# Sliding-window scores in a hybrid decoder layer: query norms applied ahead of the transposes, mask and row maximum in one VectorE operation, five instruction queues reordered

## The chip, the cores and the metric

The kernel runs on all eight cores of one Trainium2 chip. Each core takes 256 of the 2048 tokens (two tiles of 128), plus the 128 tokens before them for the sliding window; no core talks to another. The metric is the device time of the slowest core in microseconds (us).

## The reference, cut to what matters

One decoder layer: a mixer of three parallel head groups, then a SwiGLU feed-forward network (FFN).

```
proj = rms_norm(x) @ w_in                      # q_a k_a v_a | c_h c_b c_c | q_m
q_a, k_a = rms_norm per head                   # 8 query heads, 2 kv heads, head_dim 64
scores = q_a . k_a / 8 + alibi bias, masked to the 128 keys before     # own and previous block: 256 keys
probs  = softmax([scores, sink]);  attn = probs @ v_a
conv   = c_b * conv3(c_c * c_h)
mem    = softmax(rms_norm(q_m) . k_m / 8) @ v_m        # 4 heads, 256 memory tokens
x = x + [rms_norm(attn), rms_norm(conv), rms_norm(mem)] @ w_out
x = x + (silu(xn @ w_gate) * (xn @ w_up)) @ w_down,  xn = rms_norm(x)
```

The root mean square of each query head is a number for each token and head. A row maximum is subtracted ahead of the exponential.

## The kernel before, in words

All matrix products with weights run on TensorE in three passes (`three_passes`, L154 to L156): weights and activations are split into a high and a low part, and high x high, high x low and low x high are summed. Weights come in 46 pieces of 128x2048 f32. SyncE's queue loads a piece, ScalarE rounds it (`high`, L812), VectorE subtracts (`low`, L1126); there are 4 buffers for the loaded piece and 3 for each half. A `high(i)` waits until TensorE is done with piece i-3, a load of piece i until `low(i-4)` is done.

There is no loop that schedules the mixer. The order of the instructions of every engine is written out by hand, one call after another, and semaphores tie the engines together. Each of the 8 PSUM banks has a fixed list of users (`bank_uses`), so a user waits until the one before it in its bank is read.

The part that is changed is the attention. Scores are made in 12 units of two heads: `scores(a, b)` makes units a and b, units 0 to 3 are the window heads of token tile 0, 4 to 7 those of tile 1, 8 to 11 the memory heads. What follows a window unit, engine by engine:

- `turn_q(t)` (TensorE): four 128x128 transposes (L395) of the queries of tile t. `take_qT(t)` (ScalarE, L884) brings them to SBUF, with the gain.
- `scores` (TensorE, L540), 128 queries x 256 keys for each head.
- `maxima(j)` (VectorE): for each head one operation multiplies the scores by the query's 1/rms and adds the mask (L1210), then one reduction takes the row maxima of both heads (L1215), and a short one compares them with the sink (L1216).
- `exps(j)` (ScalarE, L922), `invert(j)` (VectorE, reciprocal of the sum, L1231), `scale_probs(j)` (ScalarE, L933), `turn_probs(j)` (TensorE, L551), `take_pT(j)` (ScalarE, L944), and `window_values(t)` (TensorE, L565).

The queries' 1/rms is made so: `take_q` and `square_q` (ScalarE, L871 and L876), `q_means` (VectorE, L1158 and L1155), `roots("q")` (ScalarE, a logarithm and an exponential, L851 and L852), `refine("q")` (GpSimd, one Newton step of four short operations, L161 to L164). GpSimd also multiplies the keys by their norms (`norm_heads`, L1479), for the window's keys ahead of `turn_k` and for the memory's keys ahead of `turn_km` (TensorE, L505). It folds squares (`fold`, L1487) for `mean_squares` (TensorE, L592), whose result VectorE (`group_means`, L1184), ScalarE (`roots`) and GpSimd (`refine`) turn into the norm that `add` (VectorE, L1291) uses. It puts the sinks back into the probabilities' last column (`reset_sinks`, L1495); `exps(4)` to `exps(7)` wait for one each.

Between these, TensorE has the projections: `project_mem` (24 of its passes with 512 columns for each k), `conv_channels` (six calls of 24 passes with 256 or 258 columns), and the output projection `out_conv`, `out_attn`, `out_mem` (6, 12 and 6 passes with 512 columns). `window_values` and the memory's `memory_values` (L578) multiply by the values.

Of the kernel before, what the change touches and what calls it, by code (L numbers as in the profile page):

```python
# [9 lines left out]
ALU = mybir.AluOpType  # L10
# [235 lines left out]
def build(nc, d, out):  # L246
    with ExitStack() as ctx:
        def sem(name):
            return ctx.enter_context(nc.semaphore(name))
# [21 lines left out]
        s.k_normed, s.km_normed = sem("k_normed"), sem("km_normed")  # L271
# [56 lines left out]
        def own(slot):  # L328
            return slice(slot * P, (slot + 1) * P)

        with nc.Block() as block:
# [54 lines left out]
            def _(pe):  # L386
# [96 lines left out]
                def turn_q(t):  # L483
                    U[f"q{t + 1}"].wait_read(pe)
                    use = U[f"qT{t}"]
                    use.wait_free(pe)
                    turn(use, 0, m.proj[:, t, :])
# [234 lines left out]
                turn_q(0)  # L722
                project_mem(4, 0)
                turn_mq()
                turn_k()
                rstd_row()
                project_mem(4, 1)
                conv_toks, own_toks = slice(P - HIST, SLOTS * P), slice(P, SLOTS * P)

                scores(0, 1)  # L730
                project_mem(5, 0)
                project_mem(5, 1)
                scores(2, 3)
# [70 lines left out]
            def _(act):  # L804
# [229 lines left out]
                exps(0)  # L1034
                exps(1)
                scale_probs(0)
                take_kv(1)
                high(8)
                take_qT(1)
                exps(2)  # L1040
                square_km()
                exps(3)
                high(9)
                scale_probs(1)
# [8 lines left out]
                take_turned("kmT", m.kmT[:, :, :], m.cols[:, MKG:MKG + 1])  # L1053
                scale_probs(4)
                take_pT(2)
                take_pT(3)
                exps(6)
                scale_probs(5)
                split_conv()
                split_mix("pv0", range(0, 4), 0)  # L1060
                exps(7)
                roots("conv")
                scale_probs(6)
                take_pT(4)
                take_pT(5)
                scale_probs(7)
# [3 lines left out]
                exps(8)  # L1070
                exps(9)
                scale_probs(8)
                scale_probs(9)
                split_mix("pv1", range(0, 4), 1)
                exps(10)
                take_pT(8)
                exps(11)
                scale_probs(10)
                take_pT(9)
                high(12)  # L1080
                scale_probs(11)
                roots("attn0")
                roots("attn1")
                split_mix("mpv0", range(6, 8), 0)
                take_pT(10)
                take_pT(11)
                high(13)
# [6 lines left out]
                high(15)  # L1094
# [8 lines left out]
                square_y(1).then_inc(s.squared, 1)  # L1103
                roots("y")
# [15 lines left out]
            def _(dve):  # L1120
# [72 lines left out]
                def maxima(j):  # L1193
                    t, u = ORDER[j]
                    use = U[f"s{j}"]
                    use.wait_full(dve)
                    if j == 0:
                        dve.wait_ge(s.mask_in, 16)
                        dve.wait_ge(s.newton_done, root("q"))
                        dve.wait_ge(s.prepared, 1)  # L1200
                    h = unit_slots(u)
                    at = t * Q_HEADS + unit_block(u, 0)
                    if t:

                        U[f"p{attention_unit(t - 1, u)}"].wait_full(dve)
                    if u < WINDOW_UNITS:
                        for n in range(2):
                            r = m.r["q"][:, t * Q_HEADS + unit_block(u, n):t * Q_HEADS + unit_block(u, n) + 1]
                            mask = m.mask[:, h + n, 0:3:2, :] if t == 0 else m.mask[:, h + n, 1:3, :]
                            last = dve.scalar_tensor_tensor(out=m.pr[:, h + n, 0:KEYS].rearrange("p (b k) -> p b k", b=2),  # L1210
                                                            in0=use[:, n * KEYS:(n + 1) * KEYS].rearrange("p (b k) -> p b k", b=2),
                                                            scalar=r, in1=mask, op0=ALU.mult, op1=ALU.add)
# [166 lines left out]
                low(6)  # L1379
                invert(0)  # L1380
                low(7)
                maxima(2)
                maxima(3)
                invert(1)
                invert(2)
                low(8)
                km_means()
                invert(3)
                maxima(4)
                gate(0)  # L1390
# [12 lines left out]
                low_mix("pv0", range(0, 4), 0, "attn0")  # L1403
                invert(7)
                maxima(8)
                maxima(9)
                add("conv", 0, 0, None)
                add("conv", 1, 0, None)
                add("conv", 0, 1, None)
                group_means("attn0")  # L1410
                low(10)
                invert(8)
                add("conv", 1, 1, None)
                invert(9)
                low(11)
                maxima(10)
                low_mix("pv1", range(0, 4), 1, "attn1")
                maxima(11)
                group_means("attn1")
                invert(10)  # L1420
                invert(11)
                low(12)
                low_mix("mpv0", range(6, 8), 0, "mem0")
                add("attn", 0, 0, "conv")
                add("attn", 1, 0, "conv")
                add("attn", 0, 1, "conv")
                group_means("mem0")
                low(13)
# [38 lines left out]
            def _(pool):  # L1467
# [43 lines left out]
                refine("q")  # L1511
                refine("xm")
# [91 lines left out]
```

## Time and profile before

| what | us |
|---|---|
| median of 3 runs | 312.5 (312.13 to 313.34) |
| the profiled execution | 312.23 |
| its span, slowest core (core 1) | 310.1 |
| spans of all cores | 308.5 to 310.1 |
| TensorE busy | 299.3 (97% of the span) |
| VectorE, ScalarE, GpSimd busy | 194.2, 169.0, 22.5 |

The time is that of the whole execution, the span runs from the first to the last instruction of the slowest core; 2.1 us lie around the span. A timeline row has the start, the duration, the engine and the line, the operation with what it writes and reads, and how many instructions were merged in it; a bracket gives the idle time before it and what ended that. Durations of neighbours overlap where an engine is pipelined, so what one operation costs its engine is read from start to start.

### The profile page before, as it was taken

The page shows a single profiled execution, that of the slowest core. Times are in us where ns is not written, and L with a number is a line of the kernel's source. Part 1 is how long each engine was busy: PE and PEld are TensorE (multiplying, and loading weights), DVE is VectorE, ACT ScalarE, POOL GpSimd, SP SyncE. Part 2 cuts the span into 40 slices and gives each one's busy share as a digit, 9 for nine tenths or more (in the row PEclk, how much of TensorE's full clock was granted, in tenths as well). Part 3 has the DMA queues.
Part 4 walks back from the last instruction along what each step waited for, and adds up shares of the span by engine and source line. Part 5 has one row for each costly group of instructions (what it writes and reads, how often), then busy time and mean ns, then how long its engine had stood idle before and what let it go on. Part 6 is the DMA issues. An engine that isn't in the chain of part 4 may idle for free.

```text
span 310.1 us, 4906 instructions; the slowest of 8 cores (308.5 to 310.1 us)
## 1 busy us (share of the span) xinstructions
PE 299.3 (97%) x1993; PEld 266.7 (86%) x1993; DVE 194.2 (63%) x248; ACT 169.0 (55%) x260; POOL 22.5 (7%) x67
## 2 busy tenths in 40 slices
PE   2999999999999999999999999999999999999995
PEld 2868887898777888998999989898989999998984
DVE  0659774988888479659365554547283655645443
ACT  1548978896897958475352443533433525335300
POOL 1000052013312220100000000000000000000000
PEclk9999999999999999999999999999999999999999
DMA  6999995564006161645746473554644464730003
GB/s 161 221 338 309 351 341 190 157 246 139 2 2 224 55 226 41 231 176 187 238 153 236 137 271 137 201 207 146 228 169 165 165 215 146 262 137 0 0 2 135
DMA packets 9382, 53.89 MB, mean 174 GB/s; under 512 B 1168, under 2 KB 1296, under 8 KB 3600
## 3 DMA queue, kind: packets, MB, share of 16 engines
q1 hardware_dynamic: 9360, 53.58, 50.6%
q8 instruction: 16, 0.26, 0.3%
q14 instruction: 6, 0.05, 0.0%
HBM read 52.52 MB, written 1.05 MB: 173 GB/s over the span
## 4 chain that ended last, share of the span: by engine, by line
PE 88%; DMA 4%; SPq 2%; ACT 2%; POOL 1%; issue 1%; DVE 0%; ACTq 0%; DVEq 0%
PE bank L154 26%; PE bank L155 26%; PE bank L156 26%; DMA weights_raw<-in_pieces 4%; PE bank L540 2%; PE bank L551 2%; PE bank L565 1%; PE bank L395 1%; SPq L353 1%; PE bank L428 1%; PE bank L432 1%; PE bank L430 1%; POOL rstd_km L164 1%; PE bank L578 1%; ACT probs L922 1%
## 5 line engine op out<-in xcount | busy, mean ns | idle before, releaser
L812 ACT ACTIVATE weights_high<-weights_raw 128x2048 fp32r<-128x2048 f32 x44 | 83.9, 1913 | 76.3 <-PE bank L156 76.0
L1126 DVE TENSOR_TENSOR weights_low<-weights_raw,weights_high 128x2048 fp32r<-128x2048 f32 x44 | 100.6, 2286 | 34.3 <-ACT weights_high L812 34.3
L154 PE MATMUL bank<-y_high,weights_high 128*128 128x256 f32 x352 | 99.2, 282 | 0.0
L156 PE MATMUL bank<-y_high,weights_low 128*128 128x256 f32 x352 | 98.9, 281 | 0.0
L155 PE MATMUL bank<-y_low,weights_high 128*128 128x256 f32 x352 | 98.9, 281 | 0.0
L154 PEld LDWEIGHTS bank<-y_high,weights_high 128*128 128x128 f32 x352 | 66.3, 188 | 0.7 <-issue 0.3
L155 PEld LDWEIGHTS bank<-y_low,weights_high 128*128 128x128 f32 x352 | 66.3, 188 | 0.4
L156 PEld LDWEIGHTS bank<-y_high,weights_low 128*128 128x128 f32 x352 | 66.3, 188 | 0.0
L155 PE MATMUL bank<-weights_low,hid_high 128*128 128x512 f32 x88 | 34.8, 395 | 0.0
L156 PE MATMUL bank<-weights_high,hid_low 128*128 128x512 f32 x88 | 34.8, 395 | 0.0
L154 PE MATMUL bank<-weights_high,hid_high 128*128 128x512 f32 x88 | 34.8, 395 | 0.0
L1321 DVE TENSOR_TENSOR silu_gate<-bank,rstd_row 128x512 f32<-128x512 f32 x11 | 7.6, 690 | 38.9 <-PE bank L156 38.0
L156 PEld LDWEIGHTS bank<-weights_high,hid_low 128*128 128x128 f32 x88 | 16.5, 187 | 4.0
L154 PEld LDWEIGHTS bank<-weights_high,hid_high 128*128 128x128 f32 x88 | 16.5, 188 | 3.6
L155 PEld LDWEIGHTS bank<-weights_low,hid_high 128*128 128x128 f32 x88 | 16.5, 188 | 3.5
L979 ACT ACTIVATE silu_gate<-silu_gate 128x512 f32<-128x512 f32 x11 | 7.0, 633 | 15.5 <-DVE silu_gate L1321 15.5
L154 PE MATMUL bank<-x_high,weights_high 128*128 128x258 f32 (+1 forms) x48 | 14.0, 292 | 0.0
L154 PE MATMUL bank<-weights_high,mix_high 128*128 128x512 f32 x32 | 13.5, 423 | 0.0
L155 PE MATMUL bank<-x_low,weights_high 128*128 128x258 f32 (+1 forms) x48 | 13.5, 282 | 0.0
L156 PE MATMUL bank<-x_high,weights_low 128*128 128x258 f32 (+1 forms) x48 | 13.5, 282 | 0.0
L156 PE MATMUL bank<-weights_high,mix_low 128*128 128x512 f32 x32 | 12.6, 395 | 0.0
L155 PE MATMUL bank<-weights_low,mix_high 128*128 128x512 f32 x32 | 12.6, 394 | 0.0
(209 smaller groups left out, 419.3 us busy)
## 6 DMA issues: line engine op xcount, KB each, us to landing
weights_raw<-in_pieces SPq DMA_DIRECT2D x44, 1024.0 KB, 5.4
weights_raw<-in_pieces SPq DMA_DIRECT2D x8, 256.0 KB, 10.0
mask<-in_masks SPq DMA_DIRECT2D x1, 1536.0 KB, 17.0
mem_rows<-in_mem SPq DMA_DIRECT2D x2, 512.0 KB, 14.1
out<-x_then_y SPq DMA_DIRECT2D x4, 256.0 KB, 2.2
x_then_y<-in_x SPq DMA_DIRECT2D x2, 256.0 KB, 4.6
x_then_y<-in_x SPq DMA_DIRECT2D x1, 512.0 KB, 9.5
halo_rows<-in_x SPq DMA_DIRECT2D x1, 512.0 KB, 10.8
```

Of the source, the lines that this page charges most:

```text
L154: pe.matmul(out, sh, mh, start=start, stop=False)
L155: pe.matmul(out, sh, ml, start=False, stop=False)
L156: return pe.matmul(out, sl, mh, start=False, stop=stop)
L164: return pool.tensor_tensor(z, z, t, ALU.mult)
L353: sp.dma_start(m.raw[:, i, part], d["pieces"][i][:, part]).then_inc(s.chunk_in[i][c], 16)
L395: last = pe.transpose(use[:, c * P:(c + 1) * P], of[:, (at + c) * P:(at + c + 1) * P], m.ident[:, :])
L540: done = pe.matmul(use[:, n * KEYS:(n + 1) * KEYS], q, keys, start=True, stop=True)
L551: last = pe.transpose(use[:, (2 * b + n) * P:(2 * b + n + 1) * P], m.pr[:, unit_slots(u) + n, b * P:(b + 1) * P], m.ident[:, :])
L812: act.activation(weights(m.wh, i), m.raw[:, i % RAW_SLOTS, :], ACT.Copy).then_inc(s.high_ready, 1)
L979: act.activation(m.sg[:, :, :], m.sg[:, :, :], ACT.Silu).then_inc(s.silu_ready, 1)
L1126: dve.tensor_tensor(weights(m.wl, i), m.raw[:, i % RAW_SLOTS, :], weights(m.wh, i), ALU.subtract).then_inc(s.low_ready, 1)
L1321: dve.tensor_tensor(m.sg[:, :, :], by_token(use[:, :]), row(), ALU.mult).then_inc(use.emptied, 1)
```

## The change

Four things.

1. GpSimd gets `normed_q(t)`: after `refine("q")` it multiplies the 128x512 queries of tile t by their norms, in place. `turn_q(t)` waits for it (semaphore `q_normed`), where before it waited only for `take_q`.
2. `maxima(j)` of a window unit no longer multiplies. For each head one `tensor_tensor_reduce` adds the mask to the scores and takes the row maximum of the sum with it. The reduction L1215 is gone, and the wait behind it.
3. The order of calls is new on TensorE, ScalarE and VectorE in the mixer. `turn_q(0)` and `turn_q(1)` stand together ahead of the first scores.
4. GpSimd's `refine("conv")` stands ahead of `fold("attn0")`, not behind it. ScalarE's `high(15)` stands behind `square_y(1)`.

```diff
 (TensorE)
 def turn_q(t):
-    U[f"q{t + 1}"].wait_read(pe)
+    pe.wait_ge(s.q_normed, t + 1)
...
-turn_q(0)
+rstd_row()
 project_mem(4, 0)
+turn_k()
 turn_mq()
-turn_k()
-rstd_row()
 project_mem(4, 1)
+turn_q(0)
+turn_q(1)
 scores(0, 1)
 project_mem(5, 0)
+scores(2, 3)
 project_mem(5, 1)
-scores(2, 3)
 conv_channels("h0", 6, 0, conv_toks)
-turn_q(1)
+scores(4, 5)
+turn_probs(0)
+turn_probs(1)
 conv_channels("c0", 6, 1, conv_toks)
-turn_probs(0)
-scores(4, 5)
 conv_channels("h1", 7, 0, conv_toks)
-turn_probs(1)
+turn_probs(2)
+turn_probs(3)
+turn_km()
+scores(6, 7)
 conv_channels("c1", 7, 1, conv_toks)
-turn_km()
-turn_probs(2)
-scores(6, 7)
 conv_channels("b0", B_PIECE, 0, own_toks)
-turn_probs(3)
 conv_channels("b1", B_PIECE, 1, own_toks)
 window_values(0)
+scores(8, 9)
 turn_probs(4)
 turn_probs(5)
-scores(8, 9)
 mean_squares("conv", (4,), MEAN_C, range(T))
 out_conv(0, 0)
-mean_squares("attn0", (0,), MEAN_A, (0,))
 out_conv(1, 0)
 turn_probs(6)
+scores(10, 11)
+mean_squares("attn0", (0,), MEAN_A, (0,))
 out_conv(0, 1)
 turn_probs(7)
 out_conv(1, 1)
 window_values(1)
-scores(10, 11)
 turn_probs(8)
+turn_probs(9)
 out_attn(0, 0)
+out_attn(1, 0)
 mean_squares("attn1", (0,), MEAN_A, (1,))
-turn_probs(9)
-out_attn(1, 0)
 (ScalarE)
 take_q(1)
-take_qT(0)
 square_q()
-steps.then_wait(square_mem(0))
-square_mem(1).then_inc(s.squared, 1)
-take_turned("kT", m.kT[:, :], m.cols[:, KG:KG + 1])
-take_mq()
 take_rstd_row()
 roots("q")
+steps.then_wait(square_mem(0))
+take_turned("kT", m.kT[:, :], m.cols[:, KG:KG + 1])
+square_mem(1).then_inc(s.squared, 1)
+take_mq()
 roots("xm")
+take_qT(0)
 high(6)
 high(7)
-take_kv(0)
 exps(0)
 exps(1)
+take_qT(1)
+take_kv(0)
...
 take_pT(0)
 roots("km")
-scale_probs(2)
-scale_probs(3)
 take_pT(1)
+high(8)
+high(9)
 exps(4)
 exps(5)
 (VectorE)
-    last = dve.scalar_tensor_tensor(out=..., in0=use[...], scalar=r, in1=mask, op0=ALU.mult, op1=ALU.add)
+    last = dve.tensor_tensor_reduce(out=..., in0=use[...], in1=mask, scale=1.0, scalar=MASKED,
+                                    op0=ALU.add, op1=ALU.max, accum_out=m.mx[:, h + n:h + n + 1])
 last.then_inc(use.emptied, 1)
 use.wait_read(dve)
-steps.then_wait(dve.tensor_reduce(m.mx[:, h:h + 2], m.pr[:, h:h + 2, 0:KEYS], AX_X, ALU.max))
...
+low(8)
 low(9)
-maxima(5)
-gate(1)
-maxima(6)
 invert(4)
 invert(5)
+maxima(6)
+maxima(7)
+gate(1)
+invert(6)
 convolve()
 conv_output()
-maxima(7)
 low_conv()
-invert(6)
+maxima(8)
 group_means("conv")
+invert(7)
+maxima(9)
+low(10)
+add("conv", 0, 0, None)
+group_means("attn0")
 (GpSimd)
+def normed_q(t):
+    pool.wait_ge(s.newton_done, root("q"))
+    norm_heads(m.proj[:, t, 0:MQ0], m.r["q"][:, t * Q_HEADS:t * Q_HEADS + HEADS], HEADS).then_inc(s.q_normed, 1)
 refine("q")
+normed_q(0)
+normed_q(1)
 refine("xm")
...
+refine("conv")
 fold("attn0", 0, 4, own(0))
-refine("conv")
```

The calls on VectorE and ScalarE that are not shown are moved in the same way, each to stand where TensorE's new order first needs it.

## Rows read from the trace of the kernel before

**Rows 1.** The page, part 1: busy time, share of the span.
```profile
PE 299.3 (97%) x1993; PEld 266.7 (86%) x1993; DVE 194.2 (63%) x248; ACT 169.0 (55%) x260; POOL 22.5 (7%) x67
```
**Rows 2.** TensorE's waits from 40 us on: total us, times, longest.
```profile
PE bank L395 <- DVE x_then_y L1291: 0.5, 1, 0.5
PE bank L505 <- POOL mem_kv L1479: 0.3, 1, 0.3
```
**Rows 3.** Timeline of TensorE, transposes of q and first scores.
```profile
42.15 0.60 PE L395 MATMUL bank<-ident,proj 128*128 128x128 f32 x4
...
49.72 1.13 PE L540 MATMUL bank<-kT,qT 64*128 64x256 f32 x8
...
60.61 0.60 PE L395 MATMUL bank<-ident,proj 128*128 128x128 f32 x4
```
**Rows 4.** Timeline of ScalarE, from the second tile's queries to the roots.
```profile
42.35 0.69 ACT L871 ACTIVATE proj<-bank,rstd_x 128x512 f32<-128x512 f32 x1 [1.60 <-PE bank L156]
...
43.51 1.06 ACT L876 ACTIVATE proj_sq<-proj 128x1024 f32<-128x1024 f32 x1
...
47.72 0.39 ACT L909 ACTIVATE rstd_sq_row<-bank 128x258 f32<-128x258 f32 x1
...
48.25 0.24 ACT L851 ACTIVATE log_q<-mean_sq_q 128x24 f32<-128x24 f32 x1
...
61.31 0.69 ACT L884 ACTIVATE qT<-bank,q_gains_scaled 128x512 f32<-128x512 f32 x1 [1.33 <-PE bank L395]
```
**Rows 5.** Timeline of VectorE: means of q, then the first window unit.
```profile
44.60 1.75 DVE L1158 TENSOR_REDUCE sum_sq_q<-proj_sq 128x24 f32<-128x1536 f32 x1 [1.59 <-ACT proj_sq L876]
...
50.88 0.88 DVE L1210 SCALAR_TENSOR_TENSOR probs<-bank,rstd_q,mask 128x256 f32<-128x256 f32 x2 [3.90 <-PE bank L540]
51.79 0.69 DVE L1215 TENSOR_REDUCE row_max<-probs 128x2 f32<-128x512 f32 x1
```
**Rows 6.** Timeline of GpSimd: Newton step of q, of km, and the memory's keys.
```profile
48.82 0.23 POOL L161 TENSOR_TENSOR log_q<-rstd_q 128x24 f32<-128x24 f32 x1 [4.56 <-ACT rstd_q L852]
...
49.75 0.23 POOL L164 TENSOR_TENSOR rstd_q<-rstd_q,log_q 128x24 f32<-128x24 f32 x1
...
68.83 2.16 POOL L164 TENSOR_TENSOR rstd_km<-rstd_km,log_km 128x8 f32<-128x8 f32 x1
71.07 1.18 POOL L1479 TENSOR_TENSOR mem_kv<-mem_kv,rstd_km 128x256 f32<-128x256 f32 x2
```
**Rows 7.** Timeline of VectorE in the same place.
```profile
68.65 2.28 DVE L1126 TENSOR_TENSOR weights_low<-weights_raw,weights_high 128x2048 fp32r<-128x2048 f32 x1
```
**Rows 8.** Timeline of TensorE: turning the memory's keys, mean squares, the values of tile 1.
```profile
71.71 0.28 PE L156 MATMUL bank<-x_high,weights_low 128*128 128x258 f32 x1
72.31 0.66 PE L505 MATMUL bank<-ident,mem_kv 128*128 128x128 f32 x4 [0.32 <-POOL mem_kv L1479]
...
84.65 0.61 PE L592 MATMUL bank<-cols,mix_sq 128*128 128x1 f32 x4
85.30 0.47 PE L154 MATMUL bank<-weights_high,mix_high 128*128 128x512 f32 x1
...
92.29 1.94 PE L565 MATMUL bank<-probs_turned,proj 128*64 128x512 f32 x8
...
112.53 0.51 PE L592 MATMUL bank<-cols,mix_sq 128*128 128x1 f32 x4
112.90 0.48 PE L154 MATMUL bank<-weights_high,mix_high 128*128 128x512 f32 x1
```
**Rows 9.** Timeline of VectorE: low_conv, and the convolution's mean square.
```profile
83.57 1.62 DVE L1280 SCALAR_TENSOR_TENSOR mix_low<-conv_out,cols,mix_high 128x256 fp32r<-128x256 f32 x2
...
85.30 0.16 DVE L1184 TENSOR_SCALAR mean_sq_conv<-bank 128x2 f32<-128x2 f32 x1
```
**Rows 10.** Timeline of GpSimd: Newton step of conv, later a fold of attn1.
```profile
86.00 0.19 POOL L161 TENSOR_TENSOR log_conv<-rstd_conv 128x2 f32<-128x2 f32 x1 [1.09 <-ACT rstd_conv L852]
...
96.03 1.74 POOL L1487 TENSOR_TENSOR mix_sq<-mix_sq 128x256 f32<-128x256 f32 x2 [9.01 <-ACT mix_sq L952]
```

More of the change, by code:

```diff
@@ L270, in build @@
         s.squared, s.summed, s.root_ready, s.newton_done = sem("squared"), sem("summed"), sem("root_ready"), sem("newton_done")
-        s.k_normed, s.km_normed = sem("k_normed"), sem("km_normed")
+        s.k_normed, s.q_normed, s.km_normed = sem("k_normed"), sem("q_normed"), sem("km_normed")
         s.diag_ready = sem("diag_ready")
@@ L1021, in _ @@
                 take_q(1)
-                take_qT(0)
                 square_q()
-                steps.then_wait(square_mem(0))
-                square_mem(1).then_inc(s.squared, 1)
-                take_turned("kT", m.kT[:, :], m.cols[:, KG:KG + 1])
-                take_mq()
                 take_rstd_row()
                 roots("q")
+                steps.then_wait(square_mem(0))
+                take_turned("kT", m.kT[:, :], m.cols[:, KG:KG + 1])
+                square_mem(1).then_inc(s.squared, 1)
+                take_mq()
                 roots("xm")
+                take_qT(0)
                 high(6)
                 high(7)
-                take_kv(0)
                 exps(0)
                 exps(1)
+                take_qT(1)
+                take_kv(0)
                 scale_probs(0)
+                exps(2)
+                exps(3)
+                scale_probs(1)
                 take_kv(1)
-                high(8)
-                take_qT(1)
-                exps(2)
+                scale_probs(2)
                 square_km()
-                exps(3)
-                high(9)
-                scale_probs(1)
+                scale_probs(3)
                 take_pT(0)
                 roots("km")
-                scale_probs(2)
-                scale_probs(3)
                 take_pT(1)
+                high(8)
+                high(9)
                 exps(4)
                 exps(5)
-                high(10)
[L1053 to L1058, printed above, removed]
+                take_turned("kmT", m.kmT[:, :, :], m.cols[:, MKG:MKG + 1])
+                take_pT(2)
+                scale_probs(4)
+                scale_probs(5)
+                exps(6)
+                take_pT(3)
+                high(10)
+                exps(7)
+                scale_probs(6)
                 split_conv()
                 split_mix("pv0", range(0, 4), 0)
-                exps(7)
+                take_pT(4)
                 roots("conv")
-                scale_probs(6)
-                take_pT(4)
+                exps(8)
+                exps(9)
+                scale_probs(7)
                 take_pT(5)
-                scale_probs(7)
                 high(11)
@@ L1069, in _ @@
                 take_pT(7)
-                exps(8)
-                exps(9)
                 scale_probs(8)
+                roots("attn0")
                 scale_probs(9)
@@ L1076, in _ @@
                 take_pT(8)
+                high(12)
                 exps(11)
+                take_pT(9)
                 scale_probs(10)
-                take_pT(9)
-                high(12)
                 scale_probs(11)
-                roots("attn0")
+                high(13)
+                take_pT(10)
+                split_mix("mpv0", range(6, 8), 0)
+                take_pT(11)
                 roots("attn1")
[L1084 to L1087, printed above, removed]
                 split_mix("mpv1", range(6, 8), 1)
@@ L1093, in _ @@
                 high_y("y1a")
-                high(15)
                 high_y("y0b")
@@ L1103, in _ @@
                 square_y(1).then_inc(s.squared, 1)
+                high(15)
                 roots("y")
@@ L1207, in maxima @@
                         for n in range(2):
-                            r = m.r["q"][:, t * Q_HEADS + unit_block(u, n):t * Q_HEADS + unit_block(u, n) + 1]
                             mask = m.mask[:, h + n, 0:3:2, :] if t == 0 else m.mask[:, h + n, 1:3, :]
-                            last = dve.scalar_tensor_tensor(out=m.pr[:, h + n, 0:KEYS].rearrange("p (b k) -> p b k", b=2),
+                            last = dve.tensor_tensor_reduce(out=m.pr[:, h + n, 0:KEYS].rearrange("p (b k) -> p b k", b=2),
                                                             in0=use[:, n * KEYS:(n + 1) * KEYS].rearrange("p (b k) -> p b k", b=2),
-                                                            scalar=r, in1=mask, op0=ALU.mult, op1=ALU.add)
+                                                            in1=mask, scale=1.0, scalar=MASKED, op0=ALU.add, op1=ALU.max,
+                                                            accum_out=m.mx[:, h + n:h + n + 1])
                         last.then_inc(use.emptied, 1)
                         use.wait_read(dve)
-                        steps.then_wait(dve.tensor_reduce(m.mx[:, h:h + 2], m.pr[:, h:h + 2, 0:KEYS], AX_X, ALU.max))
                         dve.scalar_tensor_tensor(out=m.nm[:, h:h + 2], in0=m.mx[:, h:h + 2], scalar=-1.0, in1=m.neg_sink[:, h:h + 2],
@@ L1379, in _ @@
                 low(6)
+                maxima(2)
                 invert(0)
+                invert(1)
+                maxima(3)
+                invert(2)
+                invert(3)
                 low(7)
[L1382 to L1385, printed above, removed]
+                maxima(4)
+                km_means()
+                maxima(5)
+                gate(0)
                 low(8)
[L1387 to L1390, printed above, removed]
                 low(9)
-                maxima(5)
-                gate(1)
-                maxima(6)
                 invert(4)
                 invert(5)
+                maxima(6)
+                maxima(7)
+                gate(1)
+                invert(6)
                 convolve()
                 conv_output()
-                maxima(7)
                 low_conv()
-                invert(6)
+                maxima(8)
                 group_means("conv")
-                low_mix("pv0", range(0, 4), 0, "attn0")
[L1404 to L1408, printed above, removed]
+                invert(7)
[3 more added lines that the diff above has]
+                group_means("attn0")
+                add("conv", 1, 0, None)
+                low_mix("pv0", range(0, 4), 0, "attn0")
+                invert(8)
+                invert(9)
                 add("conv", 0, 1, None)
-                group_means("attn0")
-                low(10)
-                invert(8)
                 add("conv", 1, 1, None)
-                invert(9)
+                maxima(10)
+                maxima(11)
+                low_mix("pv1", range(0, 4), 1, "attn1")
                 low(11)
[L1416 to L1419, printed above, removed]
                 invert(10)
@@ L1422, in _ @@
                 low(12)
+                add("attn", 0, 0, "conv")
+                low(13)
                 low_mix("mpv0", range(6, 8), 0, "mem0")
-                add("attn", 0, 0, "conv")
+                group_means("attn1")
+                group_means("mem0")
                 add("attn", 1, 0, "conv")
                 add("attn", 0, 1, "conv")
-                group_means("mem0")
-                low(13)
                 group_means("mem1")
```

## The prediction, made before the changed kernel was run

> **What bounds the kernel now.** I read the page first. TensorE is busy for 299.3 us, 97% of the span, and VectorE for 63%, ScalarE for 55% [rows 1]. So what the change saves on VectorE is worth nothing by itself. The time moves only where TensorE stops in the mixer, and the change doesn't alter TensorE's own work: the same passes, scores and transposes stand in another order. The question is which of its stops go and which come.
>
> TensorE's waits from 40 us on are two short ones [rows 2]: 0.5 us for the last additions to the residual (`add`, ahead of `turn_y`), and 0.3 us for the memory's keys. A short stop is hidden in that view, since the modelled end of a matmul overlaps it. I therefore read TensorE's timeline from start to start. Two stops can be moved by this change. A pass with 258 columns takes 0.12, so after the pass at 71.71 `turn_km` could have begun at 71.83 and began at 72.31: 0.48 lost. The two mean squares of the convolution took from 84.65 to 85.30, 0.65; the same four records take 0.37 from 112.53 to 112.90, so `out_conv(0, 0)` began some 0.28 late [rows 8]. What it waited for is `low_conv`, which ended at 83.57 + 1.62 = 85.19 [rows 9]. The stop before `turn_y(1, 0)` follows directly from the end of `out_mem(1, 0)` and one `add`, and the change has both in the same place, so it stays. **The most that can be won is 0.48 + 0.28 = 0.8 us**, with 0.1 to 0.2 more for fewer changes between kinds of matmul: about 1 us, 0.3% of the time.
>
> **VectorE's part.** A window unit costs two operations with the mask (0.91 from start to start), one reduction (0.69, some 0.72 with its wait) and a short one of 0.08: 1.7 us [rows 5]. The reduction goes. `tensor_tensor_reduce` is not in the trace. Its cheapest is what the present operation takes, 0.44 a head; its dearest is that plus a reduction of its own, 0.44 + 0.35. I take 0.44 and some 0.1 for writing out the result, 1.2 us a unit, since it streams the same 256 elements from the same places; eight units save 4 us of VectorE, and at the dear end nothing. TensorE sees neither: `scores(2, 3)` comes 4.0 us after `scores(0, 1)` starts and needs both units read, which takes 1.16 (from 49.72 to 50.88 [rows 3, 5]) plus two units, 3.6 at 1.2 and 4.5 at the dear 1.7, where it would cost 0.5 once.
> The Trainium skill, VectorE: DVE Perf Modes (Two Vector instructions with no wait between them), says that an operation that also writes out its accumulator is two instructions. No row here shows it on VectorE; by it the result is written out by an extra short instruction for each head, and the sum above would stay as it is.
>
> **The new wait at the start.** This is the part that costs. Before, `turn_q(0)` needed only `take_q`. Now the turn stands behind the whole chain of the norm. From 42.15, when `project_q` is done, to `scores(0, 1)` at 49.72 [rows 3] TensorE does one turn of q, two `project_mem` and the small turns; the new order has the same and `turn_q(1)` besides (some 0.43), so without a wait the two turns would stand at 49.3 and 49.73, and the scores at 50.16.
> The chain: `take_q(1)` at 42.35, 0.59 until the next can start, so `square_q` starts at 42.94 where it started at 43.51 (`take_qT(0)` has moved behind) [rows 4]. All of it is 0.57 earlier: the means of q start at 44.60 - 0.57 = 44.03 and end 1.75 and a short operation of 0.2 later, 46.0 [rows 5]. ScalarE does the root at once; before, it did it at 48.25. The Newton step starts 0.57 after the root (48.25 to 48.82), so at 46.58, and is done 0.93 + 0.23 later, 47.74 [rows 4, 6].
> The multiplication on GpSimd, 128x512, is not in the trace; two of 128x256 take 1.18, 0.59 each [rows 6]. Bounds: 0.6, as if size cost nothing more, and 1.2, twice. I take 1.05 each, since a part of 0.59 is fixed. So tile 0 is ready at 48.9, ahead of 49.3, and tile 1 at 49.9, behind 49.73. `turn_q(1)` then ends at 50.3.
> What is behind it: `scores(0, 1)` needs `take_qT(0)`, which before was long done. ScalarE can start it 0.70 after the turn starts (60.61 to 61.31, [rows 3, 4]), at 50.0. By then ScalarE has done, from 46.4 on, both squares of the memory, kT and mqT (in the trace they fill the time from the end of `square_q`, 43.51 + 0.95, to 47.72: 3.26 [rows 4]) and a root of 0.35: 50.0 too. It takes 0.69, so the scores start at 50.75, **0.6 us later than without the wait**. Bounds: 0.4 if ScalarE is a bit earlier, 0.9 if GpSimd takes 1.2 each.
>
> **The memory's keys.** Before, the Newton step's last operation started at 68.83 and took 2.16 us, where the same takes 0.2 elsewhere; VectorE's `low` ran from 68.65 to 70.93, and the two ended together [rows 6, 7]. A `low` reads two tensors in SBUF, and GpSimd stands still under it. In the new order `roots("km")` is followed on VectorE by a `maxima` and a `gate`, which read PSUM, and ScalarE makes `take_pT(1)` and `high(8)`, 2.4 us, before `low(8)` can start. The Newton step and the first product need 2.0 from the root, the second product starts at 2.0 and the `low` at 2.5, so it passes 0.5 us ahead of the `low`. I reckon the keys at 68.3 and `turn_km` at 69.4 or later: **-0.48**, and 0.5 us of margin.
> The Trainium skill, SBUF — State Buffer (Who interferes with whom), has this as an exclusive lock: a VectorE instruction with two SBUF inputs and a GpSimd instruction that reads SBUF, the second to come waits in full. The 2.16 us row agrees.
>
> **low(8) and low(9) in one block.** `reset_sinks(0)` and `(1)` come behind the keys' product and so fall under the two `low`s, 2.2 us each. `exps(5)` waits for the second, some 1.3 to 2 us later than ScalarE could run it, then `invert(5)`, `maxima(6)`, `maxima(7)`, `gate(1)` and `convolve` all slip. I follow this to the convolution's mean square: `low_conv` is no longer behind a `maxima`, which wins back what it had lost, and the slip takes that again. The 0.28 is not won; instead I take **+0.1** (from -0.28, if the slip is absorbed, to +0.6).
>
> **fold("attn0") behind refine("conv").** Call G the start of the convolution's group mean (85.30 before, 0.65 behind TensorE's mean squares [rows 8, 9]). The Newton step started at G + 0.70 [rows 9, 10] and needs 1.16, so its last two operations start at G + 1.25 and G + 1.53. VectorE follows G with an inversion and one `maxima` of a memory unit (0.08 + 0.69 + 0.16, about 0.95), and then the new order has `low(10)`, from G + 1.0 to G + 3.2. So the step is caught, as in the row of 2.16 us, and ends at G + 3.7. Only then comes the fold, two operations, 1.74 [rows 10], from 1.3 if quick: ready at G + 5.2, or TensorE's mean squares + 5.8. TensorE wants it after two `out_conv`, a turn of probabilities and `scores(10, 11)`: from 85.30 to 92.29 are four `out_conv`, two turns and the short statistic [rows 8], half of it is 3.4, and 1.1 for the scores [rows 3], behind 0.4 for the mean squares, 4.9. Stop: **+0.95**, from 0.4 to 1.4. In the order before, the fold stood ahead of the Newton step and had no such neighbour.
> `out_conv(0, 1)` and what follows find their banks free: the first `add` can run at G + 3.8. `out_attn(1, 0)` needs `low_mix("pv1")`, which by the same walk is 0.5 us early. From there to the FFN VectorE and ScalarE have as much room as before. `high(15)` behind `square_y(1)` ends at about 127 and `low(15)` at 129, wanted at 131: nothing. The FFN is two thirds of the span and has the same order.
>
> **The sum**: +0.6 - 0.48 + 0.1 + 0.95 - 0.15 (fewer changes of kind) = +1.0 us. Against the profiled execution, span 310.1 and time 312.23, that gives 311.1 and 313.2; the profiled one is 0.3 below the median of 312.5, and I put the changed kernel's median at 313.4. A measurement of this kernel tells about 0.5%, 1.6 us, from no change, so this is "same".
>
> **Rivals.**
> *The stop at attn0 does not come* (the Newton step slips through, or the fold is quick, and the slip of the sinks is absorbed): then +0.6 - 0.48 - 0.28 - 0.15 = -0.3, 312.2. For it: TensorE was stopped by such a clash only once before. Against it: the step's start and the `low`'s are 0.3 us apart and tied to one event. Chance 0.24.
> *The keys of the memory fall under low(8)* (slower): if `roots("km")` is over 0.5 us later against `high(8)` than I reckon, the second product waits for the end of `low(8)` at 70.4, the keys come at 71.0, and TensorE, there at 70.2, loses 0.8; if `low(9)` gets in first as well, 3. With the sum, +2.3 to +4.5 (the 0.48 is in it): 314.8 to 317. It decides at 0.5 us. Chance 0.15.
> *tensor_tensor_reduce is slow* (1.7 us a unit or more): VectorE saves nothing, `scores(2, 3)` waits 0.5, and the walk behind it loses up to 0.5 more: 314.0 to 314.6. Chance 0.08.
> *Everything fits*: no new stop, both old ones gone, -0.9 to -1: 311.5. It needs the norm 0.6 us sooner than the rows allow. Chance 0.05.
> The forecast itself, 312.7 to 314.2: 0.48.
>
> **The numbers.** Range 311.9 to 314.9, which leaves out the worst of the second rival and the best of the last. Faster by over 0.5% would be 310.9 or less, more than all stops that the change can reach: 0.05. Slower, above 314.1: the second rival, half of the third and a tenth of the forecast's own, 0.24. Same: 0.71.
>
> **What would show it.** In the changed profile: `turn_q(1)` waiting on GpSimd, then `scores(0, 1)` on ScalarE's `qT`, together 0.6 us. GpSimd's products of 128x512 near 1.05 us. No wait at L505. A GpSimd operation of `refine("conv")` stretched to some 2 us under `low(10)`, and TensorE's L592 waiting for `mix_sq`. `maxima` near 1.2 us. I am wrong if TensorE stops in other places, above all at `turn_km`, or if nothing stops it.

## The result, and the profile after

The changed kernel takes 313.3 us (median of 20 runs, 312.66 to 314.49), the kernel before 312.44 (20 runs): ratio 1.0027, 95% interval 1.0016 to 1.0039, so +0.85 us, between +0.5 and +1.2. The forecast was 313.4, +0.9 against the 312.5 then known. By the bound of 0.5% it is "same"; it is a small loss, clear of noise.

The page's first part, with the span of 311.0 us (core 6); it answers to [rows 1]:

```profile
PE 300.3 (97%) x1993; PEld 268.0 (86%) x1993; DVE 188.7 (61%) x256; ACT 169.1 (54%) x260; POOL 27.2 (9%) x69
```

VectorE lost 5.5 us of work, GpSimd got 4.7, TensorE has 1.0 more. TensorE's waits from 38 us on (total us, times, longest), to be read beside [rows 2]:

```profile
PE bank L592 <- POOL mix_sq L1490: 0.7, 1, 0.7
PE bank L395 <- DVE x_then_y L1290: 0.5, 1, 0.5
PE bank L540 <- issue: 0.5, 1, 0.5
PE bank L395 <- POOL proj L1478: 0.3, 1, 0.3
```

The wait for the memory's keys is gone, the one ahead of `turn_y` is as it was, and three are new: the mean squares of attn0 (L592), the first scores (L540), the second turn of q (L395). They are the same on all eight cores. Where TensorE stood, in its timeline of the changed kernel:

```profile
42.02 0.28 PE L514 MATMUL bank<-rstd_diagonals,ones 128*128 128x2 f32 x2
...
49.08 0.60 PE L395 MATMUL bank<-ident,proj 128*128 128x128 f32 x4
50.00 0.66 PE L395 MATMUL bank<-ident,proj 128*128 128x128 f32 x4 [0.33 <-POOL proj L1478]
51.12 1.13 PE L540 MATMUL bank<-kT,qT 64*128 64x256 f32 x8 [0.46 <-issue]
...
69.87 1.03 PE L551 MATMUL bank<-ident,probs 128*128 128x128 f32 x8
70.75 0.60 PE L505 MATMUL bank<-ident,mem_kv 128*128 128x128 f32 x4
...
84.95 0.51 PE L592 MATMUL bank<-cols,mix_sq 128*128 128x1 f32 x4
85.32 0.48 PE L154 MATMUL bank<-weights_high,mix_high 128*128 128x512 f32 x1
...
88.73 1.13 PE L540 MATMUL bank<-mem_kT,mem_qT 64*128 64x256 f32 x8
90.58 0.38 PE L592 MATMUL bank<-cols,mix_sq 128*128 128x1 f32 x2 [0.71 <-POOL mix_sq L1490]
...
94.22 1.94 PE L565 MATMUL bank<-probs_turned,proj 128*64 128x512 f32 x8
```

I measure from the end of `project_q`: 42.15 before (the turn of q), 42.02 after (the first small matmul of `rstd_row`). TensorE's stage up to `window_values(1)`, with `scores(10, 11)` counted in both (they stand ahead of it now, behind it before, 1.06):

| up to | before | after | difference in the part |
|---|---|---|---|
| `scores(0, 1)`, both turns of q done | 7.57 + 0.43 = 8.00 | 9.10 | +1.10 |
| `out_conv(0, 0)` | 43.15 | 43.30 | -0.95 |
| `window_values(1)` | 50.14 + 1.06 = 51.20 | 52.20 | +0.85 |

In the end +1.0, and nothing more is lost from there to the last instruction. (The span is longer by only 0.9, since this core was done with `project_q` 0.13 earlier.) The -0.95 is 0.48 at the memory's keys (`turn_km` follows the eight transposes at 0.88, no wait), 0.28 at the mean squares (0.37 where [rows 8] have 0.65), and a remainder of 0.2 that I put down to fewer changes of kind; no run isolates it.

### The profile page after: what moved, and what is told of

Its sections match the earlier page's. It is cut to its first block, busy times and chain, and to the rows that moved or that the text cites. A ratio compares the mean times of both kernels' runs of the same rounds, so it can differ in the third digit from the quotient of the medians.

```text
span 311.0 us, 4916 instructions; the slowest of 8 cores (309.3 to 311.0 us)
## 1 busy us (share of the span) xinstructions
PE 300.3 (97%) x1993; PEld 268.0 (86%) x1993; DVE 188.7 (61%) x256; ACT 169.1 (54%) x260; POOL 27.2 (9%) x69
## 3 DMA queue, kind: packets, MB, share of 16 engines
HBM read 52.52 MB, written 1.05 MB: 172 GB/s over the span
## 4 chain that ended last, share of the span: by engine, by line
PE 91%; DMA 3%; POOL 2%; DVE 1%; ACT 1%; issue 1%; SPq 1%; DVEq 0%; ACTq 0%
PE bank L154 26%; PE bank L156 26%; PE bank L155 26%; DMA weights_raw<-in_pieces 3%; PE bank L395 2%; PE bank L551 2%; PE bank L540 2%; PE bank L428 2%; PE bank L432 2%; PE bank L430 2%; PE bank L565 1%; POOL log_conv L162 1%; POOL proj L1478 1%; PE bank L578 1%; DVE sum_sq_q L1158 1%
```

## The experiments

Ten kernels, each timed in five rounds against the kernel before on the same chip. Where a row says "by TensorE" it is the stage of the table above, up to `window_values(1)`, on the slowest core of the profiled execution, less 51.20. In most kernels the eight cores of that execution agree on this stage within some 0.1 us, so it separates kernels whose times overlap. The exceptions are "two operations" (+1.6, +2.9 or +3.6 by core) and "the order alone" (+4.0 on one core, +2.05 on seven).

| kernel | ratio to before, 95% interval | in us | by TensorE |
|---|---|---|---|
| the change | 1.0027, 1.0016 to 1.0039 | +0.85 | +1.0 |
| turned q first | 1.0021, 1.0008 to 1.0034 | +0.65 | +0.5 |
| fold first | 1.0008, 0.9998 to 1.0018 | +0.25 | +0.4 |
| low(10) behind the add | 1.0032, 1.0022 to 1.0043 | +1.0 | +1.0 |
| two operations | 1.0099, 1.0083 to 1.0114 | +3.1 | +3.6 |
| two operations, sinks early | 1.0048, 1.0033 to 1.0064 | +1.5 | +1.55 |
| product of one head | 1.0026, 1.0014 to 1.0039 | +0.8 | +0.75 |
| the order alone | 1.0093, 1.0074 to 1.0113 | +2.9 | +4.0 |
| five moves | 0.9973, 0.9959 to 0.9988 | -0.85 | -0.85 |
| four of them | 0.9991, 0.9981 to 1.0002 | -0.3 | -0.35 |
| five moves, old operations | 1.0052, 1.0038 to 1.0065 | +1.6 | +1.1 |

### The start: turned q first

The start cost 1.1 us, not the 0.6 forecast. ScalarE, VectorE and GpSimd there, in the changed kernel:

```profile
50.00 0.20 ACT L851 ACTIVATE log_xm<-mean_sq_xm 128x2 f32<-128x2 f32 x1 [0.16 <-DVE mean_sq_xm L1155]
50.24 0.20 ACT L852 ACTIVATE rstd_xm<-log_xm 128x2 f32<-128x2 f32 x1
50.35 0.67 ACT L884 ACTIVATE qT<-bank,q_gains_scaled 128x512 f32<-128x512 f32 x1
```

```profile
49.30 0.67 DVE L1155 TENSOR_SCALAR mean_sq_xm<-sum_sq_xm 128x2 f32<-128x2 f32 x1 [3.23 <-ACT probs L829]
```

```profile
47.90 2.04 POOL L1478 TENSOR_TENSOR proj<-proj,rstd_q 128x512 f32<-128x512 f32 x2
```

GpSimd's product takes 1.02 each, as forecast (1.05), and ends at 49.94. VectorE's mean of xm, 128x2, takes 0.67 and ends with it at 49.97; where GpSimd's product is short it takes 0.17 (below). `roots("xm")` waits for that mean, and `take_qT(0)` stands behind the root. For this ScalarE lost about 0.25: its instruction before, of 0.6 from start to start, began at 49.17, so it could have gone on at some 49.76, and it went on at 50.00.

```diff
 take_mq()
+take_qT(0)
 roots("xm")
-take_qT(0)
```

> The changed kernel with one line of ScalarE moved: take_qT(0) stands ahead of roots(xm). Theory (GpSimd's products hold up VectorE's mean of xm, 0.67 us instead of 0.17, that holds up roots(xm), and take_qT(0) stands behind it): take_qT(0) starts when the turn is done, at about 49.8, and scores(0, 1) some 0.6 us earlier, about 0.05 behind turn_q(1); the later stops stay; time 0.5 to 0.6 us below the changed kernel's, +0.3 us against before (ratio 1.001). Rival (the start waits on GpSimd's product itself and on the turn of tile 1, as the prediction had it): at most 0.2 us. The second rival, that room won here is lost again at the mean squares of attn0: nothing.

`take_qT(0)` started 0.70 behind the turn, and the scores followed `turn_q(1)` with no wait of their own:

```profile
48.56 0.60 PE L395 MATMUL bank<-ident,proj 128*128 128x128 f32 x4
49.48 0.66 PE L395 MATMUL bank<-ident,proj 128*128 128x128 f32 x4 [0.32 <-POOL proj L1478]
50.07 1.14 PE L540 MATMUL bank<-kT,qT 64*128 64x256 f32 x8
```

In TensorE's stage it is worth 0.5; the two time intervals overlap, so the time alone would not show it. The forecast of the time, 0.5 to 0.6 less, is not borne out by the ratios, which differ by 0.2. The scores now come 8.56 behind `project_q`, where 8.00 would be without a wait; what is left is `turn_q(1)` waiting for the second product (0.92 from turn to turn, where one takes 0.43).

### The start: a product of one head

```diff
-norm_heads(m.proj[:, t, 0:MQ0], m.r["q"][:, t * Q_HEADS:t * Q_HEADS + HEADS], HEADS).then_inc(s.q_normed, 1)
+norm_heads(m.proj[:, t, 0:HD], m.r["q"][:, t * Q_HEADS:t * Q_HEADS + 1], 1).then_inc(s.q_normed, 1)
```

This kernel leaves out the norm of the other seven heads in both tiles. It serves for the timing alone.

> The changed kernel in which GpSimd multiplies one head of eight of each tile by its norm, so seven heads' queries keep their scale: the waits stay, the product's 1.02 us becomes 0.3. Theory: turn_q(1) does not wait, VectorE's mean of xm takes 0.17, but take_qT(0) still stands behind the ScalarE queue (mqT until 49.7, roots of xm until 50.1), so the scores start at 50.7 to 50.8 and the start still costs 0.3 to 0.4 of its 1.1: 0.4 us below the changed kernel, +0.4 against before. Rival (the product itself is the whole of the wait): 1.1 us below the changed kernel, -0.2 against before.

```profile
48.80 1.03 PE L395 MATMUL bank<-ident,proj 128*128 128x128 f32 x8
50.59 1.14 PE L540 MATMUL bank<-kT,qT 64*128 64x256 f32 x8 [0.75 <-ACT qT L884]
```

Without the product's length both turns run together, and VectorE's mean of xm took 0.17. Yet the scores start only 0.27 earlier than in the changed kernel (8.83 behind `project_q`, there 9.10), and 0.83 of the 1.10 stays; the forecast had 0.3 to 0.4 staying. So the larger part of the stop does not need GpSimd's product: the turn stands right in front of the scores, `take_qT(0)` behind the root, and ScalarE brings the turned queries late. The two causes overlap in time, so they don't add up: with `take_qT(0)` first and the product as it is, 0.56 stays.

### attn0: fold first

```diff
 fold("conv", 4, CC, slice(0, TOK))
-refine("conv")
 fold("attn0", 0, 4, own(0))
+refine("conv")
```

> The changed kernel with GpSimd's fold(attn0) ahead of refine(conv) again, as before. Theory (the mean squares of attn0 wait because the fold is queued behind a Newton step that is caught under low(10)): TensorE's wait at L592, 0.8 us, goes; the Newton step is still caught, so the first add comes at 89.4 and frees its bank at 90.1, and out_conv(0, 1) may lose 0.1 to 0.2; 0.6 to 0.8 us below the changed kernel, +0.1 us against before. Rival (the fold itself, or its squares, come late): the wait stays and the time is that of the changed kernel, +0.9.

The wait at L592 is gone (89.75, right behind the scores of 88.68), `window_values(1)` is 0.65 earlier: the theory holds. Of the 0.85 some 0.2 are given back; the forecast put that down to the add that the stretched Newton step still delays, and the first add does run late here too, at 89.29. In the changed kernel GpSimd stood so:

```profile
86.20 0.20 POOL L161 TENSOR_TENSOR log_conv<-rstd_conv 128x2 f32<-128x2 f32 x1 [2.02 <-ACT rstd_conv L852]
86.48 2.29 POOL L162 TENSOR_TENSOR log_conv<-log_conv,mean_sq_conv 128x2 f32<-128x2 f32 x1
88.84 0.20 POOL L163 TENSOR_TENSOR log_conv<-cols,log_conv 128x2 f32<-128x2 f32 x1
89.12 0.19 POOL L164 TENSOR_TENSOR rstd_conv<-rstd_conv,log_conv 128x2 f32<-128x2 f32 x1
89.27 1.26 POOL L1490 TENSOR_TENSOR mix_sq<-mix_sq 128x256 f32<-128x256 f32 x2
```

VectorE's `low(10)` ran from 86.43 to 88.71. The second operation began 0.05 behind it and ended with it.

### attn0: low(10) behind the first add

```diff
 maxima(9)
-low(10)
 add("conv", 0, 0, None)
+low(10)
 group_means("attn0")
```

> The changed kernel with VectorE's low(10) behind the first add of the convolution, not ahead of it; GpSimd's order is that of the changed kernel. Theory (the lock): the Newton step is not stretched, 1.1 us instead of 3.1; the fold is done at 88.7, ahead of the mean squares at 89.8; the wait of 0.8 us goes, -0.8 to -0.85 us against the changed kernel, 0 to +0.1 against before. Rival (GpSimd's Newton step is slow for another reason, or the order of fold and Newton step decides alone): the stretched row stays and the time too. low(10) is two us later and needed seven us after.

The forecast failed, and its reason did not. GpSimd in this kernel:

```profile
86.99 0.20 POOL L164 TENSOR_TENSOR rstd_conv<-rstd_conv,log_conv 128x2 f32<-128x2 f32 x1
87.14 3.34 POOL L1490 TENSOR_TENSOR mix_sq<-mix_sq 128x256 f32<-128x256 f32 x2
```

The Newton step was not stretched, 86.17 to 87.19. But `low(10)` now ran from 87.89, and the fold, 0.6 an operation, had its second one caught: 3.34 instead of 1.26. TensorE's wait was 0.74, as before. The same 2.1 us of standing still has only moved to the next instruction in GpSimd's queue.

### VectorE's saving: two operations again

```diff
-last = dve.tensor_tensor_reduce(..., in1=mask, scale=1.0, scalar=MASKED, op0=ALU.add, op1=ALU.max, accum_out=...)
+last = dve.tensor_tensor(m.pr[...], use[...], mask, ALU.add)
...
+steps.then_wait(dve.tensor_reduce(m.mx[:, h:h + 2], m.pr[:, h:h + 2, 0:KEYS], AX_X, ALU.max))
```

> The changed kernel with the maxima in two operations again: tensor_tensor adds the mask, tensor_reduce takes the maxima of both heads; the products on GpSimd and the new order stay. Theory (VectorE's saving is off TensorE's path): VectorE busy 5 to 6 us more, a unit 1.7 us instead of 0.9; TensorE's stops are the same but for at most 0.2 us; time of the changed kernel, +0.9 us against before, -0.1 to +0.3. Rival (the saved time is what removed the stops at the memory's keys and at the convolution's mean squares): both come back, 0.5 to 1.5 us more, +1.4 to +2.4 against before.

This is where my reasons were wrong: 2.2 us more than the change, for 0.7 us a unit (1.59 from start to start, for 0.90), and more than even the rival had. The stop is the one at the convolution's mean squares. ScalarE, on the slowest core:

```profile
71.88 0.51 ACT L922 ACTIVATE probs<-probs,neg_max 128x257 f32<-128x257 f32 x1 [0.66 <-POOL probs L1498]
...
74.08 0.51 ACT L922 ACTIVATE probs<-probs,neg_max 128x257 f32<-128x257 f32 x1 [1.11 <-POOL probs L1498]
```

and TensorE:

```profile
86.29 0.61 PE L592 MATMUL bank<-cols,mix_sq 128*128 128x1 f32 x4 [1.59 <-POOL mix_sq L1490]
```

The copies of the sinks (L1498, 128x2) had been caught under `low(8)` and `low(9)`, as the prediction had feared for the change itself. In the changed kernel they meet the same two `low`s, and what happens is a matter of hundredths: GpSimd's first copy and `low(8)` start 0.01 apart. On six cores the first copy slips through (ScalarE does not wait); on cores 0 and 2 it does not, and ScalarE waits 1.8 us there, in two waits. TensorE is late by only 0.05 on those cores. With two operations a unit four cores lost, and on those TensorE waited 1.6 us; they are the slow ones (spans 312.3 to 313.2). The four that won waited 0.3 and have 309.7 to 310.9.

The wait is not the whole price. Behind it TensorE's granted clock fell to half, 1.2 GHz of 2.4, on three of the four cores that lost. On the slowest core the passes of `out_conv` that begin at 87.54 follow each other at 0.43, where they otherwise follow at 0.23; the clock granted from 88 to 90 us was 0.50:

```profile
87.54 0.63 PE L154 MATMUL bank<-weights_high,mix_high 128*128 128x512 f32 x1
87.97 0.63 PE L155 MATMUL bank<-weights_low,mix_high 128*128 128x512 f32 x1
...
90.53 0.58 PE L155 MATMUL bank<-weights_low,mix_high 128*128 128x512 f32 x1
90.95 0.39 PE L156 MATMUL bank<-weights_high,mix_low 128*128 128x512 f32 x1
91.18 0.60 PE L551 MATMUL bank<-ident,probs 128*128 128x128 f32 x4
```

Eight steps lose 1.6 us in this way; in exchange the wait of 0.7 at attn0 is gone, as the fold had the time to end. Core 6 lost the race too and stood 1.58 us, but kept its full clock, and its stage is 0.7 shorter. So the stage divides like this, beyond the changed kernel: 0.55 on every core, 1.3 more where the copies were caught, and 0.75 more where the clock fell as well.

### Two operations, the sinks early

```diff
 refine("xm")
+reset_sinks(0)
+reset_sinks(1)
 refine("km")
 ...
 last.then_inc(s.km_normed, 1)
-reset_sinks(0)
-reset_sinks(1)
```

> The maxima in two operations, as in the run before, and GpSimd's reset_sinks(0) and (1) ahead of refine(km), so that they are done before low(8). Theory (the 2.2 us that the two operations cost came from two copies of 128x2 caught under low(8) and low(9), not from VectorE's time): exps(4) and exps(5) don't wait, the mean squares of the convolution wait 0 to 0.2 us, and the time is the changed kernel's within 0.3 us: +0.7 to +1.1 against before. Rival (VectorE's 0.8 us a unit is itself on the path that ends at the convolution's mean squares): the wait of 1.6 us stays for its larger part, +2.2 us or more against before.

No ScalarE wait for sinks; TensorE's waits at L592 are 0.3 and 0.7. The time falls from +3.1 to +1.5, not to the +0.85 of the change. Both theories hold a part. VectorE's own time costs 0.55 in TensorE's stage, on all eight cores, the same as on the cores that had won the race. The other 1.6 us of the time are the caught copies and, on most of the cores that lost, the fallen clock behind them. Together: the slack that the fused operation gives is what makes the race harmless.

### The order alone

The new order with the old operations: no product on GpSimd, `turn_q` waits for `take_q`, L1210 and L1215 are back.

> The new order alone: no product on GpSimd, turn_q waits for take_q as before, the scores are multiplied by the norm and masked in one operation and reduced in another. Theory: the start costs 0.3 to 0.4 us (take_qT(0) behind roots(xm)); the copies of the sinks are caught under low(8) and low(9), since the units take 1.7 us again, which gives 1 to 2 us of wait at the convolution's mean squares and takes part of the 0.8 us at attn0: +1.5 to +2.7 us against before. Rival (the order is as good with the old operations, the new ones only add): +0.3 us or less.

+2.9 us, at or over the upper end. The start costs nearly what it did (scores at 8.8 behind `project_q`; wait 0.7 for qT), and TensorE waits 2.3 us at the convolution's mean squares on the slowest core, with the same two waits of ScalarE for sinks and the same fall of the clock behind it (granted 0.50 from 88 to 90 us). The seven other cores won that race, wait 1.05 there, and have +2.05 in the stage. So the order is not what wins: with the old operations it costs nearly as much by the time as "two operations", the dearest kernel, and more by TensorE's stage.

### Four and five moves

The five: `take_qT(0)` ahead of `roots("xm")`; the sinks early; fold first; `low(10)` behind the add; and three passes of `project_mem(5, 0)` as cover for the turn.

```diff
 turn_q(0)
+project_mem(5, 0, range(0, 1))
 turn_q(1)
 scores(0, 1)
-project_mem(5, 0)
+project_mem(5, 0, range(1, 4))
```

> The changed kernel with five moves: take_qT(0) ahead of roots(xm); three passes of project_mem(5, 0) between turn_q(0) and turn_q(1); reset_sinks(0) and (1) ahead of refine(km); fold(attn0) ahead of refine(conv); low(10) behind the first add. Theory (the stops are the ones named and nothing stands behind them): TensorE's waits at the start, 1.1 us, and at attn0, 0.85 us, go; 1.7 to 2.0 us below the changed kernel, -0.8 to -1.1 against before, ratio 0.9965 to 0.9975. Rival (what is won comes back at the next stop, the values or the output projection): ratio 0.999 to 1.000.

> The kernel with five moves without the split of project_mem(5, 0): turn_q(0) and turn_q(1) stand side by side again. Theory (TensorE waits for GpSimd's second product, 0.45 to 0.5 us, with nothing to do, and the three passes fill that): turn_q(1) waits 0.5, the scores follow at once; 0.5 us above the kernel with five moves, -0.4 against before, ratio 0.9985 to 0.999. Rival (the wait is hidden by another stop later): the same time as with five moves.

With all five the ratio is 0.9973 (311.08 against 312.01 us), faster than both kernels, by 0.4 to 1.3 us than the one before. TensorE's only wait left from 38 us on:

```profile
PE bank L395 <- DVE x_then_y L1293: 0.5, 1, 0.5
```

Without the split it is 0.9991, which is not clear of no change. The difference of 0.5 us is `turn_q(1)` waiting for GpSimd's second product, which the three passes cover, as forecast; the time intervals overlap, but all eight cores show the 0.5 in TensorE's stage.

### Five moves, the old operations

> The five moves on the order alone: no product on GpSimd, scores scaled and masked in one operation and reduced in another. It tells what the change's two operations are worth once the stops are gone. Theory (VectorE's 0.8 us a unit is needed as slack between maxima(6) and the convolution): TensorE does not wait at the start, does not wait at attn0, and waits 0.3 to 0.6 us at the convolution's mean squares; -0.2 to -0.6 us against before, ratio 0.998 to 0.9995. Rival (the product and the fused operation buy nothing): the time of the kernel with five moves, ratio 0.9973. Second rival (the memory's keys, 0.8 us later, fall under low(8)): +1 us or more.

```profile
PE bank L594 <- POOL mix_sq L1494: 1.1, 1, 1.1
PE bank L395 <- DVE x_then_y L1294: 0.5, 1, 0.5
PE bank L542 <- DVE probs L1213: 0.5, 1, 0.5
```

+1.6 us: 2.4 above the five moves with the new operations by the times, 1.95 in TensorE's stage, on all eight cores within 0.1. So the fused operation, and the product on GpSimd that makes it possible, are worth some 2 us once the order's own stops are gone. I had expected 0.3 to 0.6 of wait and a kernel faster than before. One part is `scores(2, 3)` waiting for units of 1.7 us, 0.5; it is the price that the prediction gave for a unit that slow. The rest is the chain of `maxima` to the convolution: behind its two `low`s VectorE works without a break from 73.73 to 82.5, and `maxima(6)` and `maxima(7)` take 3.4 us of it, where with the new operations they take 1.8 and VectorE then waits 0.5 for TensorE. No race and no fall of the clock is in this figure.

## Why the prediction was right or wrong

The time and the sign of the shift came out, 313.4 against 313.3, and the sum of TensorE's stage too, +1.0. Two of its terms missed by nearly the same size in opposite directions, so the sum was nearer than its steps: that it came out within 0.1 us is luck in part.

- *The memory's keys, -0.48*: right. The second of the keys' two products started at some 68.0, `low(8)` at 68.57, so it passed, and the second rival did not come; the margin of 0.5 was there.
- *attn0, +0.95*: right in mechanism, place and size (0.8 to 0.85). The operation that was caught was the second of the Newton step, not the third, since `low(10)` started at G + 0.93 and not G + 1.0. The Trainium skill, SBUF — State Buffer (Who interferes with whom), says that the order of issue decides who waits; by that rule it depends on hundredths which one is caught, and the row of 86.48 agrees.
- *The new wait at the start, +0.6*: mis-sized, +1.1, outside its bounds of 0.4 to 0.9. GpSimd's product (1.02) and ScalarE's block (3.3) were as reckoned. ScalarE could start `take_qT(0)` 8.33 behind `project_q`, where the walk had 50.0 - 42.15 = 7.85. Half of that half us is VectorE's mean of xm under GpSimd's product, 0.67 for 0.17, with the root and `take_qT(0)` behind it; the product of one head, which takes it away, gave 0.27. I had looked at the lock only as something that VectorE does to GpSimd. The other half is the chain ahead of it: the root of q started 4.08 behind `project_q`, not 3.85. Moving `take_qT(0)` gave 0.5 back in TensorE's stage, since it no longer stands behind the root at all.
- *low(8) and low(9) in one block, +0.1*: mis-sized, -0.28. The mechanism is real, 1.8 us of wait on the two cores that lose the race, but `maxima` are quicker than I took, and the slack covers all of it but 0.05 us.
- *VectorE's part, "TensorE sees neither"*: **this step failed.** For the unit of the changed kernel the answer was right by luck of a slack; a unit takes 0.90 us from start to start, where I took 1.2. Priced from the other side, with 1.6 us a unit, the same order loses 2.2 us, 0.55 of them on every core and the rest by the lost race and the clock behind it; with 1.7 and no product on GpSimd the five moves lose 2.0 to 2.4. Only `scores(2, 3)` was walked; not the chain `exps`, `invert`, `maxima(6)`, `maxima(7)`, `convolve`, `low_conv`. The third rival had that place with half a us, 314.0 to 314.6, where two operations, at 1.6 us a unit, gave some 315.5 against the same base.
- *Fewer changes of kind, -0.15*: -0.2 as a remainder; no run shows it by itself.

The fused operation in the changed kernel, one unit:

```profile
52.25 0.42 DVE L1209 CUSTOM_DVE_ANT_1 probs<-bank,mask 128x256 f32<-128x256 f32 x1 [2.29 <-PE bank L540]
52.60 0.08 DVE L1209 DVE_READ_ACCUMULATOR2_ANT row_max<- 128x1 f32 x1
52.60 0.42 DVE L1209 CUSTOM_DVE_ANT_1 probs<-bank,mask 128x256 f32<-128x256 f32 x1
52.95 0.09 DVE L1209 DVE_READ_ACCUMULATOR2_ANT row_max<- 128x1 f32 x1
53.07 0.16 DVE L1215 SCALAR_TENSOR_TENSOR neg_max<-row_max,neg_sink 128x2 f32<-128x2 f32 x1
53.15 0.42 DVE L1209 CUSTOM_DVE_ANT_1 probs<-bank,mask 128x256 f32<-128x256 f32 x1
```

It is two instructions a head, as the rule cited ahead said (the Trainium skill, VectorE: DVE Perf Modes): the trace agrees. But the second starts with the next operation and takes no time between the two heads; 0.35 from head to head, where [rows 5] have 0.45 for the scaled sum.

## What to carry to other kernels

When the engine at the bound is 97% busy, what an edit saves on another engine is not nothing: it is slack for chains whose losers are decided by hundredths of a us, and one must price it by asking what breaks if it is taken away. When an operation moves to GpSimd, check both directions of its clash with VectorE, what stands behind the caught instruction, and where the next long VectorE operation with two SBUF tensors goes: moving it only moved the stop here. A turn or copy that others need should stand one cover (here three passes, 0.7 us) ahead of its reader, and a new order should be tried in parts: here one part was worth some 2 us and its stops cost 1.7. And a stop of TensorE can cost more than its length: look at the clock behind it.

## What the runs showed of the hardware that was not expected

- VectorE stands still under GpSimd too. A `tensor_scalar` of 128x2 took 0.67 us while GpSimd multiplied 128x512, 0.17 otherwise. In the kernel before, `low_conv` took 1.62 us for two operations [rows 9] with a fold on GpSimd beside it; after, when the fold came later, 0.88:

```profile
82.72 0.88 DVE L1279 SCALAR_TENSOR_TENSOR mix_low<-conv_out,cols,mix_high 128x256 fp32r<-128x256 f32 x2 [1.03 <-ACT mix_high L960]
```

- When the two begin within 0.01 us, either can win: on the eight cores of one execution the first copy of the sinks took 0.18 us on six and 2.3 on two.
- Behind a stop of TensorE the granted clock can fall, and need not. With two operations TensorE stood 1.6 us at the convolution's mean squares on four cores; on three of them the granted clock then was 0.50 for some 3.4 us (passes at 0.43 for 0.23), on the fourth it stayed at full.
